# A two-layer encoder on 8 cores: the first Gelus, the squares of v and constants on TensorE in the first stage

**Trace summary.** One profiled execution on the slowest core, in us unless ns is written; L12 is line 12 of the kernel. 1 busy time (PEld: TensorE's weight loads), 2 busy tenths in 40 slices (PEclk: granted clock), 3 DMA queues, 4 the chain that ended last, 5 costly groups with the idle time before them and its releaser, 6 DMA issues.

```text
span 762.3 us, 15002 instructions; the slowest of 8 cores (754.6 to 762.3 us)
## 1 busy us (share of the span) xinstructions
PE 730.1 (96%) x5300; PEld 414.6 (54%) x5300; DVE 451.3 (59%) x711; ACT 368.9 (48%) x539; POOL 342.1 (45%) x306
## 2 busy tenths in 40 slices
PE   4799999999999999999999999999999999999984
PEld 1344455555565554555744444665666766756554
DVE  2546345555555998996232343435556786786767
ACT  1689953333343443343222121325567677677652
POOL 1104444443325555776332332439446646536431
PEclk9799999999999999999999999999999999999998
DMA  8860654220003941005433522689601423432514
GB/s 175 209 251 1 106 95 78 32 50 4 1 2 55 168 78 29 14 1 166 84 102 119 221 111 110 107 274 175 165 19 41 138 80 88 140 85 70 181 31 166
DMA packets 51224, 76.68 MB, mean 101 GB/s; under 512 B 18128, under 2 KB 38224, under 8 KB 48464
## 3 DMA queue, kind: packets, MB, share of 16 engines
q1 hardware_dynamic: 44528, 52.82, 21.7%
q0 software_dynamic: 6624, 22.91, 18.6%
HBM read 77.92 MB, written 16.78 MB: 124 GB/s over the span
## 4 chain that ended last, share of the span: by engine, by line
PE 84%; DMA 5%; DVE 4%; issue 2%; POOL 2%; ACT 2%; SPq 0%; DVEq 0%; POOLq 0%; ACTq 0%
PE ps L1451 34%; PE ps L1521 8%; PE ps L1518 8%; PE ps L1552 6%; PE ps L1560 6%; PE ps L1570 5%; PE ps L1409 4%; DMA XP<-xt 3%; PE ps L1419 3%; PE ps L1625 3%; PE ps L1611 3%; DMA WV<-w_v 2%; PE ps L1532 2%; PE ps L1476 1%; ACT PR L931 1%
## 5 line engine op out<-in xcount | busy, mean ns | idle before, releaser
L1451 PE MATMUL ps<-HT,UGA 128*128 128x512 bf16 (+1 forms) x640 | 130.6, 358 | 0.0
L931 ACT ACTIVATE PR<-ps 128x2048 bf16<-128x2048 f32 x48 | 89.9, 1873 | 22.3 <-PE ps L1611 22.1
L615 POOL TENSOR_TENSOR YB<-YB,SGF 128x512 bf16<-128x512 bf16 (+1 forms) x40 | 71.5, 1810 | 43.9 <-DVE YB L1176 30.0
L1451 PEld LDWEIGHTS ps<-HT,UGA 128*128 128x128 bf16 x640 | 61.0, 98 | 54.4
L594 POOL TENSOR_TENSOR M<-M,UC 128x512 f32<-128x512 f32 (+1 forms) x40 | 53.8, 1346 | 80.6 <-DVE M L1133 79.0
L691 POOL TENSOR_TENSOR Y<-ON,SG 128x512 bf16<-128x512 f32 x31 | 42.1, 1359 | 82.7 <-DVE ON L1241 82.7
L1196 DVE TENSOR_TENSOR XO<-ps,XO 128x512 f32<-128x512 f32 (+1 forms) x40 | 25.1, 637 | 77.4 <-PE ps L1521 74.7
L905 ACT ACTIVATE SQF<-XO 128x512 f32<-128x512 f32 (+1 forms) x40 | 23.5, 587 | 96.4 <-DVE XO L1196 93.6
L1521 PE MATMUL ps<-YB,WO 128*128 128x512 bf16 (+1 forms) x320 | 68.8, 358 | 0.0
L1518 PE MATMUL ps<-YA,WO 128*128 128x512 bf16 (+1 forms) x320 | 68.8, 358 | 0.0
L1451 PE MATMUL ps<-HT,WX 128*128 128x512 bf16 (+1 forms) x320 | 63.5, 358 | 0.0
(11 more groups left out here) (133 smaller groups left out, 1211.3 us busy)
## 6 DMA issues: line engine op xcount, KB each, us to landing
XR<-x_kept SPq DMA_DIRECT2D x8, 1024.0 KB, 7.3
out<-XR SPq DMA_DIRECT2D x7, 1024.0 KB, 4.8
x_kept<-XO SPq DMA_DIRECT2D x3, 2048.0 KB, 7.1
XO<-xt SPq DMA_DIRECT2D x5, 1024.0 KB, 5.9
XP<-xt SPq DMA_DIRECT2D x8, 512.0 KB, 9.7
XP<-xt SPq DMA_DIRECT2D x4, 1024.0 KB, 7.7
UGA<-w_uga POOLq DMA_DIRECT2D x8, 512.0 KB, 6.1
WO<-w_o POOLq DMA_DIRECT2D x8, 512.0 KB, 21.4
```

The costliest lines, as they stand in the source:

```text
L615: pool.e.tensor_tensor(out=y, in0=y, in1=SGF[n % 3][:, 0:w], op=ALU.mult).then_inc(yb_done, 1)
L931: act.e.activation(out=PR[i % 2][:, j, :, :].rearrange("p h q -> p (h q)"), in_=PS[:, 0:4, :].rearrange("p b n -> p (b n)"), func=AF.Exp, ...
L1451: m = pe.e.matmul(p[:, 0:size], w(kc), HT[:, kc, n0:n0 + size], start=kc == 0, stop=kc == 7)
```

**Old kernel.**

| what | us |
|---|---|
| median of 3 runs | 762.21 (761.33 to 762.57) |
| the profiled execution | 763.96 |
| its span on the slowest core | 762.3 |
| spans of the eight cores | 754.6 to 762.3 |
| TensorE busy in the span | 730.1 (96%) |
| ScalarE busy in the span | 368.9 (48%) |
| TensorE idle before 60 us, ended by ScalarE's squares of x | 7.3 |
| TensorE idle before 60 us, ended by VectorE's HT | 5.3 |
| ScalarE from the start of Ln to the end of Exp, 512 tokens | 71.86 to 73.27 |
| from the end of a tile's squares to the start of its scaling | 67.80 to 69.00 |

**Reference program.**

```python
h = rms_norm(x, norm_0)                     # x * rsqrt(mean(x*x) + eps) * g
z = h @ w_in_0
a_u, a_v, a_gate, b_x, b_gate = jnp.split(z, ...)
v = rms_norm(jax.nn.gelu(a_v), g_v)         # mean over the 1024 columns of v
mixed = jnp.einsum('hij,bcjhd->bcihd', w_s, v) + bias
ya = jax.nn.gelu(a_u) * mixed * jax.nn.silu(a_gate)
...
```

**Change tried.** ScalarE: the factors of x's parts 2 and 3 come before the first Gelu; v's squares are a function of their own and are issued later than the Gelus of their tile; the factors of parts 4, 5 and 6 have new places. TensorE: matmuls of constants on constants (`warm`, 32, 16, 20 and 10 of them) stand between the first groups; the second halves of tiles 0 and 1 go ahead of the sums of part 4; the sums of part 6 go behind tile 10. The list of banks follows. VectorE, GpSimd and the transfers are unchanged.

```diff
@@ numbers
     r8('v', 4, 0)
-    r8('v', 5, 0)
+    G.add([3], 'v', 5, 0)
     r8('v', 6, 0)
     r8('v', 7, 0)
-    r8('n', 4)
+    next(ring)
     r8('v', 0, 1)
     r8('v', 1, 1)
+    r8('n', 4)
...
@@ act_program
-            if nb == 1:
-                act.wait_ge(v_gelu, N.nth['v', t, 1])
-                act.wait_ge(v_sum, t)
-                act.e.activation(out=JUNK[:], in_=VB[:, t, :], func=AF.Square, scale=1.0 / 32,
-                                 accum_out=ST[:, t:t + 1]).then_inc(v_sum, 1)
+        def v_squares(t):
+            act.wait_ge(v_gelu, N.nth['v', t, 1])
+            act.wait_ge(v_sum, t)
+            act.e.activation(out=JUNK[:], in_=VB[:, t, :], func=AF.Square, scale=1.0 / 32,
+                             accum_out=ST[:, t:t + 1]).then_inc(v_sum, 1)
...
         squares(2)
         squares(3)
+        norm_x(2)
+        norm_x(3)
         v_part(0, 0)
         v_part(1, 0)
-        norm_table(RD[1][:, 0, :])
-        norm_x(2)
-        norm_x(3)
         v_part(2, 0)
         v_part(3, 0)
-        squares(4)
         v_part(4, 0)
         v_part(5, 0)
-        norm_table(RD[0][:, 1, :])
-        norm_x(4)
         v_part(6, 0)
         v_part(7, 0)
-        squares(5)
+        squares(4)
+        norm_table(RD[1][:, 0, :])
+        norm_x(4)
         v_part(0, 1)
         v_part(1, 1)
-        norm_table(RD[1][:, 1, :])
+        v_part(2, 1)
+        squares(5)
+        v_part(3, 1)
+        v_squares(0)
+        v_squares(1)
+        norm_table(RD[0][:, 1, :])
         norm_x(5)
-        v_part(2, 1)
-        v_part(3, 1)
+        v_part(4, 1)
+        v_part(5, 1)
+        v_part(6, 1)
+        v_part(7, 1)
         squares(6)
-        for t in range(4, 8):
-            v_part(t, 1)
         v_part(8, 0)
         v_part(9, 0)
-        norm_x(6)
+        v_squares(2)
+        v_squares(3)
         v_part(8, 1)
         v_part(9, 1)
+        v_squares(4)
+        v_squares(5)
+        norm_table(RD[1][:, 1, :])
+        norm_x(6)
         for t in range(10, 18):
             v_part(t, 0)
             v_part(t, 1)
+            for k in ((t - 4,) if t < 14 else (2 * t - 18, 2 * t - 17)):
+                v_squares(k)
             if t == 14:
                 norm_x(7)
@@ pe_program
+        def warm(n):
+            for _ in range(n):
+                pe.e.matmul(PS[:, N.bank['n', 3], 0:128], ONES[:], ONES[:], start=True, stop=True)
...
+        pe.wait_ge(ones_set, 1)
+        warm(32)
         sums(0)
+        warm(16)
         v_two(0, 0)
+        warm(20)
         sums(1)
+        warm(10)
         v_two(2, 0)
         sums(2)
         sums(3)
         v_two(4, 0)
         v_two(6, 0)
+        v_two(0, 1)
         sums(4)
-        v_two(0, 1)
         v_two(2, 1)
+        v_two(4, 1)
         sums(5)
-        v_two(4, 1)
         v_two(6, 1)
         v_two(8, 0)
         v_two(8, 1)
-        sums(6)
         for t in range(10, 18):
             v_part(t, 0)
             v_part(t, 1)
+            if t == 10:
+                sums(6)
             if t == 14:
                 sums(7)
```

More of the change, by code:

```diff
@@ L92, in numbers @@
     r8('v', 4, 0)
-    r8('v', 5, 0)
+    G.add([3], 'v', 5, 0)
     r8('v', 6, 0)
     r8('v', 7, 0)
-    r8('n', 4)
+    next(ring)
     r8('v', 0, 1)
     r8('v', 1, 1)
+    r8('n', 4)
     r8('v', 2, 1)
     r8('v', 3, 1)
-    r8('n', 5)
     r8('v', 4, 1)
     r8('v', 5, 1)
+    r8('n', 5)
     r8('v', 6, 1)
@@ L109, in numbers @@
     r8('v', 9, 1)
-    r8('n', 6)
     for t in range(10, 18):
@@ L113, in numbers @@
         r8('v', t, 1)
+        if t == 10:
+            r8('n', 6)
         if t == 14:
@@ L777, in v_part, with norm_table @@
                              func=AF.Gelu_apprx_tanh).then_inc(v_gelu, 1)
-            if nb == 1:
-                act.wait_ge(v_gelu, N.nth['v', t, 1])
-                act.wait_ge(v_sum, t)
-                act.e.activation(out=JUNK[:], in_=VB[:, t, :], func=AF.Square, scale=1.0 / 32,
-                                 accum_out=ST[:, t:t + 1]).then_inc(v_sum, 1)
+        def v_squares(t):
[3 more added lines that the diff above has]
+                             accum_out=ST[:, t:t + 1]).then_inc(v_sum, 1)
         act.wait_ge(eps_set, 1)
         act.e.activation(out=RD[0][:, 0, :], in_=EPSC[:], func=AF.Ln).then_inc(ln_first, 1)
+        def norm_table(unused):
+            act.e.activation(out=unused, in_=EPSC[:], func=AF.Ln).then_inc(ln_first, 1)
         def norm_table(unused):
```

**Predicted.** Transfers bound the first stage up to about 41 us, then TensorE without a gap. Tile 14 starting 2.1 us later, plus one third of 3 us for slow clock, gave 765.3 us, range 761.5 to 769.0.

**Outcome.** The kernel needs nearly the same time, 0.46% more.

| | before | changed |
|---|---|---|
| median, us | 762.6 | 765.37 (764.67 to 766.36) |
| ratio to before, 95% interval | | 1.0046 (1.0035 to 1.0058) |
| span of the profiled slowest core, us | 762.3 | 763.7 |
| spans of the eight cores, us | 754.6 to 762.3 | 758.7 to 763.7 |
| TensorE's first matmul for u, chain of waits, us | 95.58 | 99.09 |

Some executions, of the kernel before and of one experiment, took 820 to 900 us at a lower granted clock on one die; they are left out of the ratios and intervals, not of the medians, so the experiments are compared by ratio.

The account below looks back on a forecast made before the run.

Parts of the forecast that it names:

- the later start of tile 14: TensorE in v: tile 14 starts near 83.7 us instead of 81.6, 2.1 us behind the kernel before.
- the slow clock behind the wait: TensorE around tile 14's wait: six us at half clock cost 3 us, of which one third was counted.
- The wait ahead of tile 14: TensorE ahead of v's tile 14: idle some 5 us for the last part's normalised x, start near 83.7.
- VectorE's order: VectorE makes the last part's normalised x, 5.4 us, only behind the scaling of tiles 0 to 7.
- ScalarE's sum: ScalarE from 43.5 us through the squares of v's tile 7: 32.6 us of work, ending near 76.3.
- The second halves of v's tiles 0 and 1: TensorE before the fifth part lands: 3.5 us moved into idle time, so tile 14 could be reached at about 78.3.
- Nothing later gives time back: After v's tile 14: TensorE stays the chain, so no later part of the kernel recovers the loss.
- The rival of the forecast: VectorE has the last factors before TensorE needs them; 3.3 us stay, ending at 758.9; chance of faster 0.15.
- Table loads: ScalarE from 43.5 us to the squares of tile 7: five loads at 1.28 us, 6.4 us together.

**Why the prediction was right.**

Measured: 2.8 us slower in the medians and 0.46% or 3.5 us by the ratio, where 2.7 to 3.1 were forecast (765.3 against a before of 762.2 to 762.6). The main cause of the loss: TensorE waits 3.98 us ahead of v's tile 14 for the normalised x of the last part. VectorE makes it only behind the scaling of v's tiles 0 to 7, and the change put the squares that the last two of these scalings need behind later Gelus on ScalarE, 5.45 us past the factor of that last part (76.24 against 70.79). With the eight factors moved ahead of the scalings on VectorE, and nothing else, the kernel took 760.27 us, a ratio of 0.9961 to the kernel before, where the change alone had 1.0046.

The mechanism was right; that the total came so close is partly luck. Of its two terms the later start of tile 14 was put too high (2.1 us, measured 1.7) and the slow clock behind the wait too low (1.0, measured 1.7).

Point by point:

- *The wait ahead of tile 14.* Forecast: tile 14 at 83.7, some 5 us of idle time ahead of it. Measured 83.23 and 3.98. (The links as the forecast lists them add up to 83.45, not 83.7.) VectorE's order was the step that carried the forecast, and it held: its idle times ahead of tiles 6 and 7 were 5.88 and 1.66 us while the next part's factor lay ready.
- *ScalarE's sum.* Forecast: 32.6 us of work from the end of the sums of x's fifth part, which the kernel before had at 43.46, so that the squares of v's tile 7 are done near 76.3. They ended at 76.24, but by two errors that cancel: those sums ended at 44.72, 1.26 later than before, and the work from there took 31.5 us. Of the links behind it (GpSimd, one scaling, eight factors) 7.15 us were forecast and 6.99 measured.
- *The second halves of v's tiles 0 and 1, 3.5 us, would be done when the fifth part lands, as constants may hold the clock, and tile 14 could start at 78.3.* This step was mis-sized: on the slowest core the clock was not held. The granted clock between 24.4 and 30.4 us was 0.58 where it had been 0.53, and 16 matmuls that took 6.34 us took 6.09. So the pair ended at 43.84, later than the fifth part's squares (42.86), and tile 13 ended at 79.25. The lead over the kernel before was 2.3 us instead of 3.3. On cores 2 and 3, where the same stretch reads 1.00, the pair was done ahead of those squares (40.92 against 41.16, and 40.32 against 40.89).
- *The clock behind the wait.* One us was counted, a third of 3; it cost 1.7: the 16 matmuls behind the wait took 5.30 us, and 3.61 when the wait was filled with matmuls whose result is thrown away, which brought the ratio down to 1.0019. The Trainium skill, TensorE: Matmul & The Clock Gate, section "What's actually happening", says that a gate passes all or half of TensorE's clock pulses depending on how busy it was recently. The filled wait agrees with it: 1.00 was granted where behind the idle one it was 0.75.
- *Nothing later gives time back.* This held. At the start of u, the product behind v, the profiled slowest cores are 3.5 us apart (99.09 against 95.58), as the later start of tile 14 (83.23 against 81.57) and its slow matmuls add up. From there to the end of the span take 664.4 to 664.9 us on all eight cores of the changed kernel and on seven of the kernel before. The eighth, the slowest one, took 666.9: it waited 2.08 us for a transposed transfer near 730 us and its next 16 matmuls took 3.53, where the other seven show 0.43 to 0.59 and 1.91. That is why the two profiled spans are only 1.4 us apart. Why that one core waited longer was not looked into.
- *The rival of the forecast, that VectorE reaches the last factors in time and a gain of 3.3 us stays.* It did not come. With the wait removed by moving the factors, the kernel is 3.0 us faster than the kernel before (0.9961), near the 3.3, but the interval of 1.8 to 4.0 us holds the lead of 2.3 as well. In these single profiled executions the gain is one of the late cores: over all eight, u starts at 91.5 to 94.0 us there, and at 90.1 to 95.4 in the kernel before.
- *Table loads.* Five were counted at 1.28 us. The Trainium skill, ScalarE: Activation LUTs, section "What ACT_TABLE_LOAD costs", gives about 2.66 us for a switch, with a drain in it. No drain shows here: a switch cost 1.30 us in ScalarE's order (load from 70.80, next Gelu at 72.10), so the measured row was the one to use.

**What to carry to other kernels.**

When work is put off on one engine, follow what waits for its result to the engine after it: what stands behind the consumer in that engine's fixed order is put off as well, even if its own input is ready. Here 2.3 us gained at the front turned into a wait of 4 us because of one instruction order that the change had not touched, and moving one call turned the loss of 0.46% into a gain of 0.39%. And price such a wait on TensorE with the slow matmuls behind it: 1.7 us on top of 3.98.

**What the runs showed of the hardware.**

- Behind a wait of about 4 us, in a stretch that was otherwise dense, the granted clock fell on all eight cores: on the slowest with the matmuls behind the wait (0.91 and 0.75 in the two stretches), on core 0 already in the wait (0.82 between 79 and 80 us, where its matmuls began again at 80.77). With 16 matmuls of 512 columns in the wait it stayed at 1.00 on all eight.
- The constants at the start made no difference to the time beyond the intervals (1.0046 with them, 1.0042 without). They did not act alike on the cores: between 24.4 and 30.4 us the changed kernel's granted clock was 1.00 on five of the eight cores, 0.75 on one and 0.58 to 0.60 on two; without them it was 0.50 to 0.73 on six cores, 0.87 and 1.00 on the others. Nor do they act alike from run to run: in the other two kernels that have them, with the wait filled and with the factors moved, it was 1.00 on four and on two cores. The slowest core was one of the low ones each time, and on that of the changed kernel the landing of x's next part (the squares of the fifth part's second half start on VectorE at 41.57 against 41.64 before) stayed as it was.
- The granted clock of the first 17 us is not to be taken at its word. In the kernel before it reads 1.00 between 11 and 17 us on the slowest core, while eight matmuls there took 3.22 us, 0.40 each, the pace of the stretch that reads 0.53. With constants ahead, another core's matmuls at 13.99 us took 0.26 each (four in 1.02 us). Why the records show it so was not looked into.
